# Reordered weight splits, reads, sums and low halves within the first sixteen gate and up products

## What was changed

In the tables of steps, the weights X7 move from step 11 to step 9, right behind X6; the row sums S(2,1) and S(4,1) move from step 9 to step 11, the low half L2 from step 10 to step 11, and L1 from step 11 to step 12. In VectorE's program the low half of X5 goes ahead of the read of product 6, and the low half of the last h2 rows goes behind the read of product 7 and not ahead of it. In SyncE's program the load of X5 goes ahead of the store of a finished piece of the hidden tile.

```diff
@@ early_steps(n) @@
             5: [("X", 4), ("S", 2, 0), ("S", 4, 0)], 6: [("q_root", 3), ("h2", 3, 0)], 7: [("X", 5), ("h2", 3, 1)],
-            8: [("S", 1, 1), ("S", 3, 1)], 9: [("X", 6), ("S", 2, 1), ("S", 4, 1)], 10: [("L", 2)], 11: [("X", 7), ("L", 1)],
-            12: [("T", 0), ("Y", 0)], 13: [("L", 3)], 14: [("T3", 0)], 15: [("Z", 0), ("L", 4)]}.get(n, [])
+            8: [("S", 1, 1), ("S", 3, 1)], 9: [("X", 6), ("X", 7)], 11: [("S", 2, 1), ("S", 4, 1), ("L", 2)],
+            12: [("L", 1), ("T", 0), ("Y", 0)], 13: [("L", 3)], 14: [("T3", 0)], 15: [("Z", 0), ("L", 4)]}.get(n, [])
@@ SyncE @@
         ffn_raw(0, 0)
         ffn_raw(0, 1)
+        ffn_raw(5, 0, True)
         store_h(0, "11")
-        ffn_raw(5, 0, True)
         ffn_raw(6, 0, True)
         store_h(1, "11")
         ffn_raw(7, 0, True)
@@ VectorE @@
         for n in range(2 * EARLY):
             if n == 0:
                 h2_low(QUADS - 2, 1)
+            if n == 7:
+                job_low(("X", 5))
             ffn_reads(n)
+            if n == 8:
+                h2_low(QUADS - 1, 1)
             for step in early_steps(n):
                 mid_step(step)
-                if step[0] in "XYZ":
+                if step[0] in "XYZ" and n != 7:
                     job_low(step)
@@
                 if step[0] == "L":
                     sum_low(*step[1:])
-                if step[0] == "h2" and step[2]:
-                    h2_low(step[1], 1)
```

## What the kernel has to compute

```python
x = x + _rmsnorm(mix, g_post_mix)
h2 = _rmsnorm(x, g_pre_ffn)
ffn = (jax.nn.silu(h2 @ w_gate) * (h2 @ w_up)) @ w_down
x = x + _rmsnorm(ffn, g_post_ffn)
```

## Where the time went without the edit

| | |
|---|---|
| median of 3 runs | 1227.35 us (1226.57 to 1230.59) |
| the profiled execution | 1227.49 us, its span 1225.7 us |
| TensorE (PE) busy | 1201.1 us, 98% of the span |
| VectorE (DVE) busy | 876.6 us, 72% |
| ScalarE (ACT) busy | 485.9 us, 40% |
| GpSimd (POOL) busy | 229.2 us, 19% |
| granted TensorE clock over the span | 0.993 |

### One profiled run, no edit

How to read it: one execution, slowest core, us unless ns; L and a number is a source line. 1 busy time by engine, 2 the same in 40 slices (tenths; PEclk the granted TensorE clock), 3 DMA queues, 4 the chain that set the end, 5 groups by cost and what they waited for, 6 DMA issues and landing times.

```text
span 1225.7 us, 23606 instructions
## 1 busy us (share of the span) xinstructions
PE 1201.1 (98%) x9397; PEld 1186.5 (97%) x9397; DVE 876.6 (72%) x1525; ACT 485.9 (40%) x997; POOL 229.2 (19%) x162
## 2 busy tenths in 40 slices
PE   9999999999999999998999999999999999999997
PEld 9899999999998999998999999999999999999996
DVE  4877566573747685789877888888888575567676
ACT  6643543625140364455422322222222335455542
POOL 1000010101010000000023255657664220000011
PEclk9999999999998999999999999999999999999999
DMA  9431100105264442234355465867675376686466
GB/s 305 107 91 36 36 19 1 37 18 88 37 106 69 106 160 83 70 96 130 87 163 162 160 208 188 265 218 241 203 246 187 125 230 203 201 256 190 142 154 118
DMA packets 174014, 169.82 MB, mean 139 GB/s; under 512 B 23144, under 2 KB 126328, under 8 KB 173376
## 3 DMA queue, kind: packets, MB, share of 16 engines
q1 hardware_dynamic: 171728, 164.78, 45.4%
q0 software_dynamic: 2176, 3.52, 1.8%
HBM read 116.73 MB, written 52.58 MB: 138 GB/s over the span
## 4 chain that ended last, share of the span: by engine, by line
PE 61%; DVE 5%; issue 1%; ACT 0%; DVEq 0%; ACTq 0%
PE pair L1808 33%; PE pair L1848 18%; PE pair L1767 6%; PE pair L1548 3%; DVE mix L2289 1%; DVE mix L2314 1%; DVE w_lo L2247 1%; DVE qinv L2285 1%; PE pair L1739 0%; PE pair L1680 0%; PE pair L1750 0%; DVE act_lo L2297 0%; DVE mix L2452 0%; DVE acc L2351 0%; DVE mix L2272 0%
## 5 line engine op out<-in xcount | busy, mean ns | idle before, releaser
L1808 PE MATMUL pair<-act_hi,w_hi 128*128 128x258 f32 x704 | 199.6, 284 | 4.3 <-DVE w_lo L2247 2.7
L1808 PE MATMUL pair<-act_hi,w_lo 128*128 128x258 f32 x704 | 198.9, 283 | 0.0
L1808 PE MATMUL pair<-act_lo,w_hi 128*128 128x258 f32 x704 | 198.7, 282 | 0.0
L1848 PE MATMUL pair<-a_ring,w_hi 128*128 128x258 f32 x1056 | 189.6, 283 | 0.6 <-DVE mix L2452 0.5
L1548 PE MATMUL pair<-act_hi,w_hi 128*128 128x344 f32 x528 | 177.8, 337 | 0.2 <-DVE w_lo L1921 0.2
L1548 PE MATMUL pair<-act_hi,w_lo 128*128 128x344 f32 x528 | 170.0, 322 | 0.0
L1548 PE MATMUL pair<-act_lo,w_hi 128*128 128x344 f32 x528 | 169.7, 321 | 0.0
L1848 PEld LDWEIGHTS pair<-a_ring,w_hi 128*128 128x128 f32 x1056 | 162.5, 189 | 1.6 <-DVE mix L2452 0.9
L1808 PE MATMUL pair<-s_hi,w_lo 128*128 128x258 f32 x528 | 149.3, 283 | 0.0
L1808 PE MATMUL pair<-s_hi,w_hi 128*128 128x258 f32 x528 | 149.2, 283 | 0.0
L1808 PE MATMUL pair<-mix_r,w_hi 128*128 128x258 f32 x528 | 149.0, 282 | 0.0
(11 more groups left out here) (323 smaller groups left out, 2639.3 us busy)
## 6 DMA issues: line engine op xcount, KB each, us to landing
raw<-w_up_dram SPq DMA_DIRECT2D x26, 512.0 KB, 5.1
a_in<-h_sums SPq DMA_DIRECT2D x44, 258.0 KB, 3.4
rawx<-w_gate_dram SPq DMA_DIRECT2D x22, 512.0 KB, 4.8
w_quarter<-w_down_dram SPq DMA_DIRECT2D x44, 256.0 KB, 3.9
w_sums<-w_quarter SPq DMA_DIRECT2D x44, 256.0 KB, 4.6
rawx<-w_sums SPq DMA_DIRECT2D x44, 256.0 KB, 3.8
raw<-w_in_dram SPq DMA_DIRECT2D x18, 512.0 KB, 4.4
h_scratch<-mix SPq DMA_DIRECT2D x23, 258.0 KB, 2.1
```

Source lines behind the costliest of these rows:

```text
L1808: mm = pe.matmul(pair[psum_pair(n)][:, s, 0:QW], a[:, r, half + k, :], b, start=(k == 0 and i == 0), stop=(k == 3 and i == 2))
L1848: mm = pe.matmul(dpair(mt)[:, s, 0:a.shape[1]], b[:, cut], a, start=(m == 0 and n == 0), stop=(m == HALVES - 1 and n == 2))
```

## Forecast, written ahead of the run

The prediction took TensorE to bound the stretch, with at most 4.2 us to win. Its effects came to +1.6 us at product 16, so 1227.35 + 1.6 = 1229.0 us, range 1226.0 to 1231.5.

## On the chip

The kernel needs nearly the same time, 0.37% more.

The changed kernel took 1233.28 us (median of 12 runs, 1230.66 to 1239.28), the kernel before 1228.02 us beside it (12 runs, 1224.86 to 1232.75). The ratio is 1.0037, 95% interval 1.0022 to 1.0051: about 4.5 us slower (0.0037 x 1228; the medians themselves lie 5.3 us apart), where the prediction had 1.6 us.

The account below looks back on a forecast made before the run.

Parts of the forecast that it names:

- TensorE bounds the stretch: In the sixteen products TensorE stands idle three times, 4.2 us in all, so at most 4.2 us, 0.34%, can be won.
- First wait: Ahead of product 9, for X5's low half: it trades places with product 6's read, same start at 565.7, nothing won.
- Second wait: Ahead of product 10, for the read of product 7: the read comes at about 567.3, the wait goes, 1.5 us won.
- Third: X7's load lands at about 576.8, ScalarE's copy of product 9 ends at 578.4, product 12 starts about 4 us late.
- The read of product 11: On VectorE, behind the late row sums and L2: it ends at 585.1 and holds product 14 by 1 us.
- VectorE's sums and L2 come late: Row sums come from 579.7, then L2; Y0 is ready at about 591.1, where product 16 could start at 589.5 before.
- the sum: The net effect at product 16: +1.6 us, which stays because later products had no waits.
- The low clock: TensorE's clock behind its idle time: the prediction names no such term and adds no time for it.
- If X7 held up nobody: The contrary, faster case for the stretch: waits two and three would go, 1224.3 us.
- The strongest way to slower: X7's load lands later and VectorE, some 4 us behind, delays L3, Z0, L4 for products 18 and 19: +5 us, 1232.4 us.

## Review

### Why the prediction was right in its direction and wrong in its size

The main cause of the measured outcome (ratio 1.0037, interval 1.0022 to 1.0051; about 4.5 us slower): the change puts the split of the weights X7 into step 9, where their load has not landed, and puts row sums and their low half L2, which could have been made meanwhile, behind it. VectorE and ScalarE go through their work in order, so VectorE stood idle for 4.70 us ahead of X7's low half, with 5 us of work (row sums 2.49, L2 2.46) waiting behind it, and everything after came late: product 16 started 4.38 us later, counted from the start of product 1 (all such counts below are from there). With the table of steps put back and the rest of the change kept, product 16 was 3.70 of the 4.38 us sooner (ratio 0.9997, interval 0.9969 to 1.0025); with the load of X7 issued 8.0 us sooner (at 24.6 and not 32.6 us) it was 3.32 us sooner (ratio 1.0001, interval 0.9975 to 1.0027); with the row sums alone put back ahead of X7 it was 1.99 us sooner. Times below that are called those of the kernel before are the changed kernel's less 0.89 us, by which it was late at the start of product 1.

- *TensorE bounds the stretch and stands idle only 4.2 us in it, so that is all that can be won.* Right: three waits of 1.13, 1.53 and 1.59 us are all that the stretch had, and no wait follows in the products behind it.
- *First wait: X5 and the read of product 6 change places, nothing won.* Right. Product 9 waited 1.13 us for the low half before and 1.23 us for the read after.
- *Second wait: the read of product 7 comes before VectorE waits for the last h2 rows, and 1.5 us are won.* Right as to the wait: it is gone. That it was worth 1.5 us was not shown: with the table of steps put back and this part of the change kept, the 1.53 us went into the next wait, for X7, which grew from 1.59 to 2.88 us. Product 13 started 0.39 us sooner than before the change, TensorE's clock was then granted at half for about 3 us, and product 16 started 0.68 us later, not sooner. What was won stood open to be lost again as long as X7's load came when it came.
- *Third: the load of X7 lands at about 576.8, the copy of product 9 ends at 578.4, product 12 starts 4 us late.* Right in the mechanism, short in size. In the time of the kernel before the load landed at about 577.5, 4.25 us behind its issue and not 3.6, although the median of the three such loads there was 4.1 us; product 12 waited 4.48 us. But this wait alone does not set the time: with the copy of product 9 put ahead of X7 it vanished, and product 15 started where it did in the changed kernel (at 50.69 and 50.67 us), held by waits of 2.99, 0.75 and 2.12 us instead. It counts once VectorE's chain is shorter: with the row sums put back ahead of X7, TensorE's own path still made product 16 2.39 us late.
- *The read of product 11 ends at 585.1 and holds product 14 by 1 us.* This wait did not come. The read ended at 585.9 in the time of the kernel before, but product 12 had taken 4.47 us at the low clock and not 2.9, so product 14 could start only at 586.6.
- *VectorE's sums and L2 come late, and the weights Y0 of product 16 are ready at about 591.1, where product 16 could start at 589.5: the sum is + 1.6 us.* This is the step that failed. VectorE's chain itself was foreseen: in the time of the kernel before, Y0's low half was ready at 591.9, 0.8 us late, nearly all of it the later load. But ScalarE's queue meets TensorE one product sooner: the copy of product 12, for which product 15 waits, stands behind Y0's high half, so it comes when VectorE's weight sums are done. ScalarE's timeline in the kernel before shows the two, one behind the other:

```profile
585.18 1.06 ACT L1103 ACTIVATE w_hi<-t 128x1024 fp32r<-128x1024 f32 x1 [3.84 <-DVE t L2257]
586.15 0.58 ACT L1103 ACTIVATE v<-pair 128x516 f32<-128x516 f32 x1
```

  In the changed kernel the copy ended at 592.0 of its span, and product 15 waited another 1.60 us although product 14 had already ended late; product 16 started at 594.2 in the time of the kernel before (595.11 - 0.89), not at 591.1. Of the 3.1 us missed, 0.7 are the later load, which moved the whole chain; the other 2.4 come in at product 15, by the copy that the sum left out. Two runs give most of these back: product 16 was 1.95 us sooner with that copy moved ahead of Y0 and 1.99 with the row sums put back, and then TensorE's own path, with the low clock in it, held it. (Product 16 started at 589.84 and not 589.5 before the change, so the sum, 1.6 us for 4.38, missed 2.8 us.) With the copy moved, product 21 was only 0.40 us sooner, as the read of product 14 and the low half for product 21 then came late: the backlog is VectorE's.
- *The low clock.* The sum put it at nothing, without a reason. Behind the 4.48 us wait the granted clock was 0.50, the 1.2 GHz level, for about 3.4 us, which is 1.7 us of work. In the changed kernel it did not set the time, since product 15 waited another 1.60 us for the copy anyway; it does where the copy comes sooner, as above.
- *If X7 held up nobody, two waits would go, 1224.3 us.* With the load issued 8.0 us sooner X7 held up nobody, and product 16 still started 1.06 us later than before the change: the row sums still came behind X7, product 14 waited 0.73 us for the read of product 11 and product 15 2.15 us for the copy of product 12, and the low clock behind that made product 15 take 4.42 us and not 2.96.
- *The strongest way to slower: X7 later and VectorE some 4 us behind, + 5 us, 1232.4 us.* This is close to what was measured, by half of its mechanism: VectorE's lag was the cause, but it struck at product 15, not at products 18 and 19. It was given as a tail, where ScalarE's two rows above would have made it the likeliest case.

The Trainium skill, page "DMA: Bandwidth & Descriptors", section "Rules for kernel authors", advises to issue a DMA early, compute, and wait on its semaphore late. These traces agree: the load took 4.25 us from issue to landing, the kernel before began row sums 0.64 us behind the issue and went on to L2, the changed one waited first and computed after, and with the load issued 8.0 us sooner the same order of work cost 1.06 us at product 16 in place of 4.38.

What stays open: the 0.89 us that the changed kernel was late before product 1 was not pursued; the anchors of the other runs lie between 540.46 and 545.20 us and go with no edit, so it is taken as the spread of runs.

### What to carry to other kernels

On engines that work in order, an early place in the program for a step whose input has not landed is a late place for everything behind it: put ready work ahead of the wait, or move the load first and the step after. When a queue is delayed, follow it to the first thing that any other engine takes from it, copies that free a buffer among them, and not to the product one has in mind. A wait that is removed ahead of another wait of the same engine is not won until the second is gone too, and joining two short waits into one long one can cost more than both did.

### What the runs showed of the hardware that was not expected

In the stretch of the sixteen products, over all these traces, TensorE's granted clock fell to the lower of its two levels (0.50, 1.2 GHz) behind idle times of 4.48, 4.40, 4.38, 2.99, 2.88, 2.15 and 2.12 us, and stayed there for about 3 us; behind 1.60, 1.59, 1.53 and 1.24 us it stayed at 1.00. It did not fall at the same moment in each: behind the 2.15 us it read 0.98 for the first full microsecond of matmuls (587 to 588 us) and 0.50 for the three that followed, while ahead of the 2.88 us wait's end it was low already (0.94 from 579 to 580 us, 0.50 from 580 on, with the first matmul at 580.40).

The length of one idle time does not decide it. Earlier in the same executions TensorE waits once for `q_lo`. In the kernel before the clock fell behind that wait; with the row sums put back the wait was longer, and the clock stayed at 1.00. Start of the matmul and the granted clock from 48 to 49 us, first before, then with the row sums put back:

```profile
46.94 0.36 PE L1624 MATMUL pair<-k_hi,q_hi 128*128 128x256 f32 x1 [2.59 <-DVE q_lo L2096]
48.00:49.00 1.00, 1.00 (x5) 1.00 (x5) 0.93 (x4) 0.00 (x0) 0.00 (x0) 0.50 0.00 0
...
46.54 0.36 PE L1624 MATMUL pair<-k_hi,q_hi 128*128 128x256 f32 x1 [2.78 <-DVE q_lo L2096]
48.00:49.00 1.00, 1.00 (x9) 0.98 (x8) 0.96 (x5) 0.00 (x0) 0.00 (x0) 1.00 0.00 0
```

None of the edits touches this place. With the load of X7 early the same wait was 2.47 us, and the clock stayed at 1.00 too. With the row sums put back the clock also fell at about 318 us, where the last wait of TensorE had been one of 0.69 us, some 2 us earlier. So these traces give no safe length, only cases.

Where the low clock lay on the path, its cost could be read: product 15 took 4.42 us in place of 2.96, and three products 9.99 us in place of 8.92. So a change that only gathers idle time in one place can lose 1 to 1.5 us to the clock: with the table of steps put back, two waits of 1.53 and 1.59 us became one of 2.88, and 0.39 us won by product 13 was 0.68 us lost at product 16.

The Trainium skill, page "TensorE: Matmul & The Clock Gate", section "Part 1: The HAM clock gate (the "warmup" mystery)", says that the gate is no boost: half rate is the resting state, and activity releases it. The traces agree as far as they go, with 0.50 behind most of the longer idle times and 1.00 again after about 3 us of matmuls.
